# Reordering the loads at the start of a two-block diffusion kernel

## The diff under test

The vector loads move from SyncE's queue to ScalarE's, behind `ctx`, so SyncE begins with the `w_ada` pieces. The little loads are split by layer: layer 0's are issued by ScalarE after silu, layer 1's by SyncE after the three `w_in` loads of layer 0. The wait for them moves from the first norm to the norm of the heads of each layer. `ctx` has a semaphore of its own.

```diff
-        small_loads = []
+        small_loads = ([], [])
         for l in range(DEPTH):
-            small_loads.append((w_router[:, l, :, :], ...
+            small_loads[l].append((w_router[:, l, :, :], ...
...
-        N_VEC, N_SMALL = len(vec_loads), len(small_loads)
+        N_VEC, N_SMALL = len(vec_loads), len(small_loads[0])
@@ SyncE
-            for dst, src in vec_loads:
-                sp.dma_start(dst, src).then_inc(S("vecs_landed"), 16)
             for step in EARLY_STEPS:
                 load_mod_step(*step)
             sp.wait_ge(S("gate_rows_clear"), 1)
...
                 for u in range(3):
                     load_cols(w, 512 * u, 512 * u + 512)
+                if l == 0:
+                    for dst, src in small_loads[1]:
+                        sp.dma_start(dst, src).then_inc(S("smalls_landed_1"), 16)
                 for step in LATE_STEPS[l].values():
                     load_mod_step(*step)
@@ VectorE
             def heads_norm(l, own):
 
+                dve.wait_ge(S(f"smalls_landed_{l}"), 16 * N_SMALL)
                 spans = [(t, 0 if t in own else 8) for t in range(TILES)]
...
             dve.wait_ge(S("vecs_ready"), due("vecs_ready"))
-            dve.wait_ge(S("smalls_landed"), 16 * N_SMALL)
-            dve.wait_ge(S("x_landed"), 16 * 2)
+            dve.wait_ge(S("x_landed"), 16)
+            dve.wait_ge(S("ctx_landed"), 16)
@@ ScalarE
-            act.dma_start(X[:, 2:4, :], A["ctx"][0].rearrange("(t p) n -> p t n", p=P)).then_inc(S("x_landed"), 16)
-            for dst, src in small_loads:
-                act.dma_start(dst, src).then_inc(S("smalls_landed"), 16)
+            act.dma_start(X[:, 2:4, :], A["ctx"][0].rearrange("(t p) n -> p t n", p=P)).then_inc(S("ctx_landed"), 16)
+            for dst, src in vec_loads:
+                act.dma_start(dst, src).then_inc(S("vecs_landed"), 16)
             act.wait_ge(S("small_ready_a"), due("small_ready_a"))
...
                     act.activation(silu_c[:, l, :, s], vecs[:, l, 16 + 8 * s:24 + 8 * s], ACT.Silu).then_inc(S("silu_c_ready"), 1)
                     act.wait_ge(S("silu_c_ready"), due("silu_c_ready"))
+            for dst, src in small_loads[0]:
+                act.dma_start(dst, src).then_inc(S("smalls_landed_0"), 16)
```

More of the change, by code:

```diff
@@ L268, in build @@
         VEC_ROWS = (80, 80, 90, 54)
-        small_loads = []
+        small_loads = ([], [])
         for l in range(DEPTH):
[L271 to L274, removed]
+            small_loads[l].append((w_router[:, l, :, :], A["w_router"][l].rearrange("(p k) e -> p k e", p=P)))
+            small_loads[l].append((qk_gain[:, l, 0, :], A["q_norm_g"][l].partition_broadcast(P)))
+            small_loads[l].append((qk_gain[:, l, 1, :], A["k_norm_g"][l].partition_broadcast(P)))
+            small_loads[l].append((sinks[:, l, :], A["sink"][l].partition_broadcast(P)))
             for n, ap in enumerate((A["norm2_g"][l], A["b_ada"][l][3 * D:4 * D], A["b_ada"][l][4 * D:5 * D])):
-                small_loads.append((vec_rows[:, l, n, :], ap.rearrange("(p k) -> p k", p=P)))
-        N_VEC, N_SMALL = len(vec_loads), len(small_loads)
+                small_loads[l].append((vec_rows[:, l, n, :], ap.rearrange("(p k) -> p k", p=P)))
+        N_VEC, N_SMALL = len(vec_loads), len(small_loads[0])
         def split_heads(b, pairs, dst, h0, cols, p0):
```

## The computation

```python
silu_c = jax.nn.silu(c)
silu_cc = jax.nn.silu(c_ctx)[None]
for l in range(DEPTH):
    mod = silu_c @ w_ada[l] + b_ada[l]          # w_ada[l]: 1024 x 6144
    mod_c = silu_cc @ w_ada[l] + b_ada[l]
    sh1, sc1, g1, sh2, sc2, g2 = jnp.split(mod, 6, axis=-1)
    ...
    h = modulate(rms_norm(x, norm1_g[l]), sh1, sc1)      # rms_norm * (1 + sc1) + sh1
    hc = modulate(rms_norm(xc, norm1_g[l]), csh1, csc1)
    y, yc = mixer_sublayer(h, hc, cos, sin, w_in[l], q_norm_g[l], k_norm_g[l], sink[l], ...)
    ...
```

## The kernel as it stood

| what | value |
|---|---|
| time, median of 3 | 2664.39 us (2661.04 to 2672.77) |
| the profiled execution: its time, its span | 2662.35 us, 2660.5 us |
| TensorE busy, mean granted clock | 2233.8 us (84%), 0.901 |
| SyncE issues the 19 vector loads (L1691) | 0.73 to 8.4 us |
| SyncE issues the four `w_ada` pieces (L1678) | 8.43 to 16.67 us |
| TensorE's turn of the vectors (L1304) begins | 14.69 us |
| ScalarE issues constants, `x`, `ctx`, then 14 little loads | 0.73 to 18.8 us |
| ScalarE's silu (L2349): table load, then six operations | 21.03 to 23.75 us |
| first conditioning product (L1321) begins | 27.13 us |
| first projection (L1355) begins | 64.12 us |
| DMA rate 0 to 4, 4 to 8, 16 to 20 us | 156, 395, 285 GB/s |

### Profiler output for the unedited kernel

How to read it: one execution, slowest core, us unless ns; L and a number is a source line. 1 busy time by engine, 2 the same in 40 slices (tenths; PEclk the granted TensorE clock), 3 DMA queues, 4 the chain that set the end, 5 groups by cost and what they waited for, 6 DMA issues and landing times.

```text
span 2660.5 us, 21275 instructions
## 1 busy us (share of the span) xinstructions
PE 2233.8 (84%) x8516; PEld 1070.4 (40%) x8516; DVE 757.7 (28%) x1738; ACT 365.0 (14%) x830; POOL 0.2 (0%) x4
## 2 busy tenths in 40 slices
PE   4978899996888898969799878888876978767997
PEld 2444544444433232325354432222222445336873
DVE  2154301124212221243421221111114558533001
ACT  1036410001100000001530110000000132201000
POOL 0000000000000000000000000000000000000000
PEclk8978799997898999989799889999997989778999
DMA  8103512211399999982364349999997101432341
GB/s 321 63 32 128 213 55 72 103 64 63 134 429 429 428 428 428 428 327 95 127 253 159 157 169 429 429 429 429 427 428 308 62 34 64 183 141 103 127 150 71
DMA packets 106261, 593.20 MB, mean 223 GB/s; under 512 B 8011, under 2 KB 11803, under 8 KB 81459
## 3 DMA queue, kind: packets, MB, share of 16 engines
q1 hardware_dynamic: 101907, 583.43, 54.3%
q10 hardware_dynamic: 4256, 8.41, 0.9%
HBM read 590.77 MB, written 1.05 MB: 222 GB/s over the span
## 4 chain that ended last, share of the span: by engine, by line
PE 70%; DMA 13%; DVE 12%; issue 3%; ACT 2%; ACTq 1%; DVEq 0%
PE bank L1355 22%; PE bank L1580 17%; DMA weight_ring<-in_w_up_e 9%; PE bank L624 6%; PE bank L1304 4%; DMA arena<-in_w_up_e 3%; PE bank L400 3%; PE bank L642 3%; PE bank L1607 3%; PE bank L1479 3%; PE bank L1321 3%; PE bank L1551 2%; PE bank L1568 2%; DVE arena L1891 1%; PE bank L1337 1%
## 5 line engine op out<-in xcount | busy, mean ns | idle before, releaser
L1355 PE MATMUL bank<-weight_ring,arena 128*128 128x512 f32 (+1 forms) x1408 | 599.9, 589 | 7.0 <-DVE small L1801 2.3
L1580 PE MATMUL bank<-weight_ring,arena 128*64 128x512 f32 (+1 forms) x1664 | 504.3, 652 | 114.4 <-DMA weight_ring<-in_w_up_e 90.7
L1355 PEld LDWEIGHTS bank<-weight_ring,arena 128*128 128x128 f32 x1408 | 269.6, 192 | 333.8 <-issue 324.3
L1580 PEld LDWEIGHTS bank<-weight_ring,arena 128*64 128x64 f32 (+1 forms) x1664 | 144.3, 134 | 381.9 <-issue 377.3
L1304 PE MATMUL bank<-const,arena 128*128 128x128 f32 (+3 forms) x818 | 135.6, 328 | 138.1 <-DVE arena L1753 62.6
L1580 PE MATMUL bank<-arena 128*64 128x512 f32 (+1 forms) x384 | 185.5, 640 | 19.1 <-DMA weight_ring<-in_w_up_e 14.6
L1304 PEld LDWEIGHTS bank<-const,arena 128*128 128x128 f32 (+3 forms) x818 | 119.7, 191 | 188.0 <-DVE arena L1753 66.0
L1607 PE MATMUL bank<-weight_ring,arena 128*64 128x512 f32 (+1 forms) x800 | 177.8, 593 | 0.4 <-DMA weight_ring<-in_w_down_e 0.4
L624 PE MATMUL bank<-arena,weight_ring 128*128 128x256 f32 x704 | 154.3, 383 | 1.0 <-DVE small L1801 1.0
L2333 ACT ACTIVATE arena<-bank 64x512 f32<-64x512 f32 (+1 forms) x64 | 37.7, 589 | 825.5 <-PE bank L1580 825.4
L624 PEld LDWEIGHTS bank<-arena,weight_ring 128*128 128x128 f32 x704 | 135.2, 192 | 20.1 <-DVE small L1801 1.4
(11 more groups left out here) (330 smaller groups left out, 1649.3 us busy)
## 6 DMA issues: line engine op xcount, KB each, us to landing
weight_ring<-in_w_gate_e SPq DMA_DIRECT2D x52, 2048.0 KB, 15.4
weight_ring<-in_w_up_e SPq DMA_DIRECT2D x52, 2048.0 KB, 12.3
weight_ring<-in_w_down_e SPq DMA_DIRECT2D x50, 2048.0 KB, 11.9
weight_ring<-in_w_ada SPq DMA_DIRECT2D x24, 2048.0 KB, 10.0
weight_ring<-in_w_in SPq DMA_DIRECT2D x23, 2048.0 KB, 8.2
arena<-in_w_down_e SPq DMA_DIRECT2D x14, 2048.0 KB, 14.2
arena<-in_w_gate_e SPq DMA_DIRECT2D x12, 2048.0 KB, 16.3
arena<-in_w_up_e SPq DMA_DIRECT2D x12, 2048.0 KB, 14.9
```

The lines of the kernel that those rows point to most:

```text
L1355: mm = pe.matmul(b[:, 0:c1 - c0], lhs[:, k, t * P:t * P + P], slot_view(r)[:, k, c0:c1], start=(k == 0), stop=(k == ks - 1))
L1580: mm = pe.matmul(banks_[n][c:c + R, :], xgT[:, KH * half + k, e, 0:R], wide(r)[:, k, n * 512:n * 512 + 512], start=(half == 0 and k == 0), ...
```

## A guess before measuring

VectorE, not TensorE, was taken to pace the kernel's start; releasing the norm frees about 5 us, then weight and vector arrival bounds. With 8.6 us less before the first projection, it predicted 2656 us, range 2645 to 2667.

## Timing with the edit

Change in run time: -0.36%.

| kernel | median us (runs) | lowest to highest | ratio to before, 95% interval |
|---|---|---|---|
| before | 2663.24 (22) | 2653.34 to 2676.18 | |
| after | 2654.38 (22) | 2645.43 to 2663.54 | 0.9964 (0.9949 to 0.9979) |

The change makes the kernel 8.9 us faster by the medians. The ratio and its interval come from the single runs and not from the two medians; they say 0.36%, with an interval of 0.21 to 0.51%. The profiled execution of after took 2649.47 us, with a span of 2647.6 us (2660.5 us before). Single executions of one kernel differ by 20 us, so no effect of some microseconds is read from a span; it is read from marks at the start. A mark too is that of one execution, and it moves with the moment at which TensorE's clock falls or rises.

A forecast was written before the change was run, and what follows sets the result against it.

The forecast's parts named there:

- the likeliest case: Whole kernel: a time within 0.5% of before, chance 0.82; faster by over 0.5% had 0.14, slower 0.04.
- what the norm is worth: Kernel start, VectorE: releasing the first norm from its wait for the little loads frees about 5 us.
- what the reordered loads are worth: Kernel start: beyond the norm's 5 us, arrival of weights and vectors decides; second weight pair only some 3.5 us earlier.
- the early request for weights buys little: Weights asked for at about 1 us, not 8.43; engines already full, 12.5 MB takes 32 us, second pair near 34.5 us.
- the vectors near 23.5 us: Conditioning vectors, behind constants and context on ScalarE's queue, land after 8.2 MB moved, near 23.5 us instead of 14.7.
- norm, products and turns: Before the first projection: products 28.5 to about 41 us, norm 26 to 40, turns 6.16 us, ending near 47.2.
- the rest moves along: After the start: everything behind is released by progress and shifts with the 8.6 us saved before the first projection.

## Review

### Why the prediction held in time and where its steps failed

**The time.** The forecast was 2656 us within 2645 to 2667, and in the likeliest case a change of no more than 0.5%. It is 2654.38 us, 8.9 us less than before; the forecast was 8.4 us less than the 2664.39 us known then. The total was right in part by luck, as steps missed in opposite directions.

**The main cause is the norm's wait.** VectorE works in program order, and its first norm (of the tokens) waited for 14 little loads that the norm does not read, until 37.66 us; behind it stand the row sums, which add up the halves of TensorE's two conditioning products (vector times `w_ada`) and which TensorE must turn into columns before the first projection. With that wait moved and no load moved, the kernel took 2654.08 us (ratio 0.9970, 0.9952 to 0.9987) and the first projection started at 54.44 us, against 64.12 us before and 53.71 us with the whole change. With the whole change but the wait put back it took 2661.34 us (0.9997, 0.9977 to 1.0017), and the projection started at 64.22 us.

**Failed step: what the norm is worth.** The prediction said that releasing the norm frees about 5 us and that the other 3.6 of its 8.6 us come from the arrival of weights and vectors. The 5 us are only the wait: 4.99 us before the turns, 0.38 us after. With the wait alone moved the projection starts 9.7 us earlier, and with the whole change 10.4 us. Besides the 5.1 us of wait, the turns of rows got faster: 6.08 us to the next step at a granted clock of 0.50 before, 3.67 us with the wait alone moved. In all four kernels without the wait they took 3.5 to 4.3 us, and with the wait put back into the changed kernel 6.1 us. The prediction priced them at 6.16 us. The other 2.2 us of the 9.7 (the second product ends 1.0 us earlier, and the stretch from the tokens' turn to the projection is 7.22 instead of 8.41 us) are not shown to come from the wait. "TensorE: Matmul & The Clock Gate" in the Trainium skill, section "What's actually happening", says that the clock is set from how busy TensorE has been lately, 2.4 GHz when active and 1.2 GHz when idle. The stretches agree for the turns: 1.00 in 44 to 48 us of the changed kernel, without the pause, and 0.50 in 52 to 56 us with the wait put back, behind a pause of 6.66 us. The pause ahead is not all: with the vectors' loads put ahead of the tokens' the turns had none, and the clock was still 0.50 in 46 to 52 us.

**Failed with it: what the reordered loads are worth.** The forecast was 3.6 us; beside the moved wait they bring 0.7 us at the projection's start, in single profiles. They are two parts of opposite sign. Asking for the little loads later, the rest of the kernel being that with the moved wait, let the second pair of weights land 2.4 us sooner (35.95 instead of 38.35 us) and the projection start at 52.02 instead of 54.44 us; the prediction had no term for this. Moving the vectors behind constants and tokens, so that the weights are asked for first, then cost 1.7 us (53.71 us). By VectorE's first copy of a projection result the three parts are 11.4, 0.7 and -1.7 us, so the whole reordering is 1.0 us behind the moved wait alone. The medians (2654.08, 2652.43 and 2654.38 us) do not tell these three kernels apart.

**Held: the early request for weights buys little.** The weights were asked for 7.7 us earlier (0.73 instead of 8.43 us), but the engines were already full with constants and tokens, and 12.5 MB at their rate need over 30 us. The last piece was forecast near 34.5 us; the DMA share falls from 1.02 in 28 to 32 us to 0.48 in 32 to 36 us. The vectors put back ahead of the weights, on the same queue, gave 2652.43 us (0.9962) and a projection at 52.02 us, earlier than the changed kernel's. "DMA: Bandwidth & Descriptors" in the Trainium skill, section "Issuing engines are not separate DMA queues", says that DMAs issued from different engines run on the same 16 DMA engines. The rates agree: 391 GB/s before and 410 GB/s after in 28 to 32 us, nearly the same, though the issues are divided otherwise.

**Failed step: the vectors near 23.5 us.** They were complete at 28.55 us. The step took them to be in when 8.2 MB had moved, about twice the bytes of constants and tokens, as if both queues shared the engines evenly and the vectors came in right behind `ctx`. `ctx` was in at 20.7 us; the vectors took 7.8 us more. The trace of the changed kernel counts what moved from 20.7 to 28.5 us (queue; packets, MB, share of the engines):

```profile
q1 hardware_dynamic: 771, 3.06, 97.3%
q10 hardware_dynamic: 376, 0.12, 6.3%
```

q10 is ScalarE's queue, q1 SyncE's. The many small packets went through beside the weights' large ones at a rate of one to two, and so 0.12 MB took 7.8 us; that this turn-taking by packets is the cause is inferred from the counts. With the vectors ahead of the tokens they were in at 18.32 us, again 8 us behind the load ahead of them. The products then still ended at 42.87 us, as the last weights were awaited until 36.28 us and the second product ran at half clock. With the vectors ahead of the weights on SyncE's queue they ended at 40.90 us, 2.0 us sooner than in the changed kernel.

**Failed, but cancelled: norm, products and turns.** The forecast was: first product at 28.5 us, end of both near 41, norm from 26 to 40 us, turns of 6.16 us, done at 47.2 us. The first product started at 33.65 us, 5 us late, and the norm ran from 30.96 to 41.63 us, as both had to await the vectors. But since all weights were there, both products ran in one block of 9.23 us, not the forecast 12.5 us, and the turns took 3.5 us, so they were done at 46.8 us. A start 5.2 us late and work 5.9 us shorter cancelled by luck; the time was better forecast than its steps.

**Held: the rest moves along.** The projection starts 10.4 us earlier, the last broadcasts of a gate 12.5 us, in this pair of executions. The changed kernel with the wait put back shows how far such late marks can be read: its projection started 0.1 us later than before, its last broadcasts 5.6 us later (2399.33 us). That the gain stays is shown by the runs' 8.9 us (0.21 to 0.51%), and not finer.

### What to carry to other kernels

A wait that stands ahead of work which does not need it can cost more than its length if an engine works in program order: look for what stands behind it, and ask at which clock TensorE works after the pause (here the turns took 6.1 us behind one and 3.5 to 4.3 us without). When the DMA engines are full, an earlier issue mostly changes who lands late: ask which load is needed first, put off those that nobody needs yet, and expect many small packets beside a stream of large ones to take longer than their bytes say. Try the parts of a combined change alone: here one moved line carried the effect, and of the reordered loads, in single profiles, one part helped and one cost.

### What the runs showed of the hardware

The granted clock in a stretch reads 1.00 from the start of the trace, though TensorE had done next to nothing. In the changed kernel the first product's pace tells otherwise. Its weight loads by the timeline:

```profile
35.35 0.20 PEld L1321 LDWEIGHTS bank<-weight_ring,silu_c 128*32 128x32 f32 x4 [0.66 <-issue]
36.21 0.20 PEld L1321 LDWEIGHTS bank<-weight_ring,silu_c 128*32 128x32 f32 x4 [0.66 <-issue]
...
38.41 0.12 PEld L1321 LDWEIGHTS bank<-weight_ring,silu_c 128*32 128x32 f32 x4 [0.31 <-issue]
38.84 0.12 PEld L1321 LDWEIGHTS bank<-weight_ring,silu_c 128*32 128x32 f32 x4 [0.31 <-issue]
```

Groups of four matmuls begin every 0.86 us at first and every 0.43 us later, while the stretch shows 1.00 for both. In the kernel before, the second product has the same groups under a granted clock of 0.50 (38 to 42 us):

```profile
39.77 0.23 PEld L1321 LDWEIGHTS bank<-weight_ring,silu_c 128*32 128x32 f32 x4 [0.63 <-issue]
40.62 0.22 PEld L1321 LDWEIGHTS bank<-weight_ring,silu_c 128*32 128x32 f32 x4 [0.63 <-issue]
```

They begin 0.85 us apart, so the slow pace in the changed kernel is that of half clock. The column did not show it before its first fall; the spacing of equal matmuls did.
